# Adding up the squares of eleven norms on GpSimd before TensorE sums them

### What is the reference?

```python
def rmsnorm(x, g):
    xf = x.astype(jnp.float32)
    y = xf * lax.rsqrt(jnp.mean(xf * xf, axis=-1, keepdims=True) + EPS)
    return (y * g.astype(jnp.float32)).astype(x.dtype)

def first_block(x, mem, ...):
    h = rmsnorm(x, norm_mix_g[l])                                       # norm 0
    x = x + gated_branch_mixer(h, ...)
    x = x + memory_cross_attention(rmsnorm(x, norm_x_g[l]),             # norm 3
                                   rmsnorm(mem, norm_mem_g[l]), ...)    # norm 1
    x = x + hierarchical_moe(rmsnorm(x, norm_ffn_g[l]), ...)            # norm 4
    return rmsnorm(x, norm_f_g)                                         # norm 5

def second_block(x, mem, ...):
    h = rmsnorm_2(x, pre_mix_g[l])                                      # norm 6
    ...
    x = x + rmsnorm_2(mixed, post_mix_g[l])                             # norm 7
    h = rmsnorm_2(x, pre_x_g[l])                                        # norm 8
    m = rmsnorm_2(mem, mem_norm_g[l])                                   # norm 2
    x = x + rmsnorm_2(memory_cross_attention_2(h, m, ...), post_x_g[l]) # norm 9
    h = rmsnorm_2(x, pre_ffn_g[l])                                      # norm 10
    x = x + rmsnorm_2(conv_ffn(h, ...), post_ffn_g[l])                  # norm 11
    return x
```

### Which lines change?

GpSimd adds pairs of tiles onto tiles 0 and 1, two tiles (512 columns) at a time, each add waiting for the one before, and then adds tile 1 onto tile 0. TensorE sums tile 0 alone; for norms 4 and 5 it sums tiles 0 and 6, where 6 is the sum of 6 and 7; norms 7, 9 and 11 sum tile 0 and the raw tiles 6 and 7. Norm 0 stays as it was.

```diff
-def folded(k, m):
-    return 4 * k + m + 1 - sum(x < k for x in BY_COLUMNS)
+SUM_TILES = {0: (0, 2, 4, 6), 4: (0, 6), 5: (0, 6)}
+
+
+def sum_tiles(k):
+    return SUM_TILES.get(k, (0,))
+
+
+def folded(k, i=0):
+    return sum(len(sum_tiles(x)) for x in range(k)) + i + 1
...
             def stats(k, columns=False):
...
-                for m in range(4):
-                    pe.wait_ge(sq_folded, folded(k, m))
-                    last = matmul(psum[:, STAT, 0:T], ones, sq[:, 2 * m, :], m == 0, m == 3)
+                tiles = sum_tiles(k)
+                for i, c in enumerate(tiles):
+                    pe.wait_ge(sq_folded, folded(k, i))
+                    last = matmul(psum[:, STAT, 0:T], ones, sq[:, c, :], c == 0, c == tiles[-1])
                 if columns:
                     for t in range(TT):
-                        for m in range(4):
-                            last = matmul(psum[:, STAT, T + t:T + t + 1], sq[:, 2 * m, t * P:(t + 1) * P],
-                                          ones[:, 0:1], m == 0, m == 3)
+                        for c in tiles:
+                            last = matmul(psum[:, STAT, T + t:T + t + 1], sq[:, c, t * P:(t + 1) * P],
+                                          ones[:, 0:1], c == 0, c == tiles[-1])
...
             def row_stats(k):
...
-                for m in range(4):
-                    if m < 3:
-                        pe.wait_ge(sq_folded, folded(k, m))
-                    else:
+                pe.wait_ge(sq_folded, folded(k))
+                for c in (0, 6, 7):
+                    if c == 6:
                         pe.wait_ge(sq_ready, 4 * k + 4)
-                    for c in ((2 * m,) if m < 3 else (6, 7)):
-                        for t in range(TT):
-                            last = matmul(psum[:, b, T + t:T + t + 1], sq[:, c, t * P:(t + 1) * P], ones[:, 0:1],
-                                          c == 0 and t == 0, c == 7, skip_group_check=True)
+                    for t in range(TT):
+                        last = matmul(psum[:, b, T + t:T + t + 1], sq[:, c, t * P:(t + 1) * P], ones[:, 0:1],
+                                      c == 0 and t == 0, c == 7, skip_group_check=True)
...
             for t in range(TT):
-                for m in range(4):
+                for i, c in enumerate(sum_tiles(4)):
                     if t == 0:
-                        pe.wait_ge(sq_folded, 4 * 4 + m + 1)
-                    last = matmul(psum[:, STAT, T + t:T + t + 1], sq[:, 2 * m, t * P:(t + 1) * P], ones[:, 0:1],
-                                  m == 0, m == 3)
+                        pe.wait_ge(sq_folded, folded(4, i))
+                    last = matmul(psum[:, STAT, T + t:T + t + 1], sq[:, c, t * P:(t + 1) * P], ones[:, 0:1],
+                                  i == 0, i == 1)
...
-            def fold(k, m):
-
-                pool.wait_ge(sq_ready, 4 * k + m + 1)
-                nc.gpsimd.tensor_tensor(sq[:, 2 * m, :], sq[:, 2 * m, :], sq[:, 2 * m + 1, :], ALU.add).then_inc(sq_folded, 1)
-
-            for k in range(1, 7):
-                for m in range(4):
-                    fold(k, m)
-            for m in range(3):
-                fold(7, m)
...
+            added = [0]
+
+            def fold(k):
+
+                n = 3 if k in BY_COLUMNS or len(sum_tiles(k)) > 1 else 4
+                pool.wait_ge(sq_ready, 4 * k + 1)
+                for m in range(1, n):
+                    pool.wait_ge(sq_ready, 4 * k + m + 1)
+                    nc.gpsimd.tensor_tensor(sq[:, 0:2, :], sq[:, 0:2, :], sq[:, 2 * m:2 * m + 2, :],
+                                            ALU.add).then_inc(sq_added, 1)
+                    added[0] += 1
+                    pool.wait_ge(sq_added, added[0])
+                nc.gpsimd.tensor_tensor(sq[:, 0, :], sq[:, 0, :], sq[:, 1, :], ALU.add).then_inc(sq_folded, 1)
+                if len(sum_tiles(k)) > 1:
+                    pool.wait_ge(sq_ready, 4 * k + 4)
+                    nc.gpsimd.tensor_tensor(sq[:, 6, :], sq[:, 6, :], sq[:, 7, :], ALU.add).then_inc(sq_folded, 1)
+
+            for k in range(1, 12):
+                fold(k)
...
```

More of the change, by code:

```diff
@@ L442, in build @@
         sq_folded = sem("sq_folded")
+        sq_added = sem("sq_added")
         stats_done = sem("stats_done")
@@ L2274, in _ @@
             dve.wait_ge(logits_done, 1)
-            dve.wait_ge(sq_folded, 4 * 4 + 1)
+            dve.wait_ge(sq_folded, folded(4))
             v.tensor_copy(logits[0:20, :], psum[0:20, 6, 0:T]).then_inc(logits_ready, 1)
```

### Where does the old version spend its time?

One profiled execution on the slowest core, in us unless ns is written; L12 is line 12 of the kernel. 1 busy time (PEld: TensorE's weight loads), 2 busy tenths in 40 slices (PEclk: granted clock), 3 DMA queues, 4 the chain that ended last, 5 costly groups with the idle time before them and its releaser, 6 DMA issues. The chain is left out here.

```text
span 1056.2 us, 17363 instructions
## 1 busy us (share of the span) xinstructions
PE 1018.8 (96%) x6916; PEld 942.9 (89%) x6916; DVE 738.7 (70%) x1126; ACT 515.1 (49%) x742; POOL 38.8 (4%) x49
## 2 busy tenths in 40 slices
PE   6999999999999989999999999999999999999996
PEld 6999998989989868888789999886998889999996
DVE  5699778459646677878859578765375369787874
ACT  3445542314533276767754535453554455454553
POOL 0001001000001000000003000000110110000000
PEclk9999999999998889999999999999999999999998
DMA  7855534446510378978863434022443236555531
GB/s 281 312 177 176 186 121 140 169 154 218 188 66 1 120 237 281 337 275 289 309 223 120 154 121 164 22 81 79 141 163 118 80 130 202 187 185 173 197 120 40
DMA packets 48883, 177.90 MB, mean 168 GB/s; under 512 B 5424, under 2 KB 5680, under 8 KB 48560
## 3 DMA queue, kind: packets, MB, share of 16 engines
q1 hardware_dynamic: 47808, 173.04, 47.6%
q10 hardware_dynamic: 1008, 3.94, 1.0%
HBM read 175.91 MB, written 1.05 MB: 168 GB/s over the span
## 5 line engine op out<-in xcount | busy, mean ns | idle before, releaser
L1497 ACT CAST wh<-raw 128x1024 fp32r<-128x1024 f32 x288 | 300.1, 1050 | 312.1 <-PE psum L661 272.6
L1940 DVE TENSOR_TENSOR wl<-raw,wh 128x1024 fp32r<-128x1024 f32 x288 | 344.8, 1230 | 88.8 <-ACT wh L1497 85.8
L661 PE MATMUL psum<-xh,wh 128*128 128x256 f32 x968 | 277.1, 286 | 1.5 <-DVE xl L1978 0.8
L661 PE MATMUL psum<-xl,wh 128*128 128x256 f32 x968 | 273.8, 283 | 0.0
L661 PE MATMUL psum<-xh,wl 128*128 128x256 f32 x968 | 273.8, 283 | 0.0
L661 PEld LDWEIGHTS psum<-xh,wh 128*128 128x128 f32 x968 | 185.6, 192 | 4.0 <-DVE xl L1978 2.0
L661 PEld LDWEIGHTS psum<-xl,wh 128*128 128x128 f32 x968 | 185.7, 192 | 0.3
L661 PEld LDWEIGHTS psum<-xh,wl 128*128 128x128 f32 x968 | 185.7, 192 | 0.0
L661 PE MATMUL psum<-wh,slots 128*128 128x512 f32 x320 | 103.4, 396 | 3.0 <-DVE wl L1940 3.0
L661 PEld LDWEIGHTS psum<-wh,slots 128*128 128x128 f32 x320 | 61.2, 191 | 16.0 <-issue 3.2
L1909 POOL TENSOR_TENSOR sq<-sq 128x256 f32<-128x256 f32 x41 | 38.1, 942 | 1005.6 <-ACT sq L1427 1005.6
(11 more groups left out here) (253 smaller groups left out, 1656.7 us busy)
## 6 DMA issues: line engine op xcount, KB each, us to landing
raw<-stream_in SPq DMA_DIRECT2D x326, 512.0 KB, 4.5
memn<-mem_t_in ACTq DMA_DIRECT2D x2, 1024.0 KB, 9.3
xT<-x_t_in SPq DMA_DIRECT2D x2, 512.0 KB, 5.0
out_t<-xT SPq DMA_DIRECT2D x4, 256.0 KB, 2.1
const<-const_in ACTq DMA_DIRECT2D x1, 581.0 KB, 3.6
mask<-mask_in ACTq DMA_DIRECT2D x1, 512.0 KB, 14.5
vm<-moe_in ACTq DMA_DIRECT2D x1, 402.5 KB, 4.1
small<-small_in ACTq DMA_DIRECT2D x1, 223.5 KB, 4.8
```

Source lines behind the costliest of these rows:

```text
L661: return nc.tensor.matmul(out, w, x, start=start, stop=stop, **kw)
L1497: nc.scalar.copy(wh[:, SLOT[c], :], raw[:, c % RAW, :]).then_inc(hi_ready, 1)
L1940: return v.tensor_tensor(out, a, b, op)
```

### What were the times without the change?

| what | value |
|---|---|
| time, median of 3 runs | 1057.92 us (1057.32 to 1058.51) |
| the profiled execution's own time | 1058.12 us |
| its span in the profile | 1056.2 us |
| mean granted TensorE clock | 0.979 of full speed |
| TensorE matmuls busy | 1018.8 us (96%) |
| VectorE busy | 738.7 us (70%) |
| ScalarE busy | 515.1 us (49%) |
| GpSimd busy | 38.8 us (4%), 41 adds of `sq` at 942 ns mean |
| HBM, mean over the span | 168 GB/s |

### Did it help?

The kernel now needs 0.68% less time.

The changed kernel takes 1050.62 us (median of four runs, 1050.37 to 1051.29) against 1057.85 us before: a ratio of 0.9932 (95% interval 0.9915 to 0.995), 7.2 us less. The forecast was 1050.0 us, between 1047.0 and 1054.0.

A forecast was written before the change was run, and what follows sets the result against it. TensorE, busy 96% of the span, was taken to bound the kernel nearly everywhere the change acts. Terms -7.7 - 1.4 - 0.9 - 0.9 + 0 + 2.2 gave -8.7 us; less a 0.7 us allowance, 1050.0 us, range 1047.0 to 1054.0.

The forecast's parts named there:

- The removed records: Sums of norms 1 to 4 and 6 to 10: records leaving TensorE's queue save their time almost one for one, 10.9 us.
- six full sums: Norms 1, 2, 3, 6, 8 and 10: each loses six records, about 1.3 us, in all 7.7 us.
- the columns of norms 6 and 4: Sums by columns: norm 6 loses 12 of 16 records, 1.4 us; norm 4 loses 8 of 16, 0.9 us.
- norms 7 and 9: Each loses 8 of 20 column records but must wait for the last square: 0.45 us saved each.
- its rival: Projections: weight splitting on ScalarE and VectorE paces them, freed slots turn idle, waits stay: about 1061 us; chance of slower 0.03.
- The wait at the end: Norm 11: the chain of adds delivers its tile at 1047.2, twelve records follow to 1048.7 instead of 1046.5: 2.2 us later.
- Norm 5: GpSimd's adds end near 564 us instead of 561.8, so the 0.9 us saved is lost to a wait: zero.
- The allowance of 0.7 us: Taken off the gain for places where TensorE gives the time back to a wait for VectorE or ScalarE.

### Why the forecast of a gain held, and where single steps missed

The forecast was 1050.0 us, and the kernel took 1050.62. The main cause of the gain is the matmuls taken out of TensorE's queue; each shows as two records in the trace. A sum stands in that queue between projections, and TensorE is busy 96% of the span. With the matmuls of eight of the eleven sums put back, and GpSimd's long adds kept, the kernel took 1062.66 us instead of 1050.62 (1057.85 before the change). So without the removed records nothing is left of the gain, and the long adds are a cost. The steps of the forecast, one by one:

- **The removed records: 10.9 us foreseen, 10.5 found.** The forecast counted 7.7 us for six full sums, 1.4 and 0.9 us for the columns of norms 6 and 4, and 0.45 us each for norms 7 and 9. In the trace a full sum went from 1.89 to 0.59 us, and the columns of norm 4 from 1.84 to 0.95 us. Norms 7 and 9 gave 0.38 and 0.39 us, with a wait of 0.34 and 0.35 us for the last square in front of their raw tiles. The forecast named as its rival that the splitting of weights on ScalarE and VectorE paces the projections and the freed slots turn into idle time, for about 1061 us. That did not come about: from the sum of norm 1 to the root of norm 4, 4.5 of the 4.8 us counted for these four norms were found.
- **The wait at the end: 2.2 us foreseen, 3.3 found.** That the chain of adds on GpSimd would hold the last sum back was right: with that norm alone put back the kernel took 1047.47 us, 3.15 us less. The term was mis-sized by the sum behind the wait. Its twelve records were taken at 0.12 us each, about 1.5 us. With the matmuls of eight other sums put back they did take 1.47 us, and then the stretch from first square to root was 2.06 us longer than before (6.42 against 4.36), close to the forecast. In the changed kernel they took 2.69 us: TensorE stood idle for 2.91 us, and its mean granted clock, 1.00 from 1033 to 1035 us, was 0.50 from 1037 to 1039 us, that is 1.2 instead of 2.4 GHz. The same idle time stood before the 1.47 us, at a clock of 1.00, so why the clock fell in one kernel and not in the other is open.
- **Norm 5: nothing foreseen, 0.84 us lost.** The forecast set the saved matmuls against a wait and called it even. It counted three long steps and the second tile, over 7.7 us after the first square; the chain is two long and two short adds, and ended 8.2 us after it (551.84 to 560.02). TensorE waited for it twice, 0.30 and 0.90 us. The two short adds took 1.60 and 1.70 us beside VectorE's work, where such an add takes 0.72 us at the end of the kernel. With that norm put back, the stretch from its squares to its root fell from 8.98 to 8.14 us.
- **Norm 6: a step that the forecast did not have, 1.1 us lost.** It asked only whether a sum would have to wait for GpSimd, and the sum of norm 6 did not. But the longer adds of this norm slow VectorE, which makes the inputs of the projections ahead of that sum: two low parts took 1.90 instead of 1.36 us, TensorE waited 0.80 us for them, twice, and its waits for VectorE in this stretch grew from 0.77 to 2.05 us. With short adds for this norm alone the stretch between the root of norm 5 and the sum of norm 6 fell from 20.50 to 19.33 us. The VectorE operation that started 0.12 us behind a GpSimd add ended 1.09 us after it, and such a subtraction takes 1.22 us when undisturbed: it took 2.32 us, so it lost 1.10 us, nearly all of the 1.23 us that the add still ran. By "Who interferes with whom" of the page "SBUF — State Buffer" in the Trainium skill, a VectorE instruction with two inputs in SBUF contends with a GpSimd instruction that reads SBUF, and what they contend for is an exclusive lock. These rows agree.
- **The allowance of 0.7 us** for waits for VectorE and ScalarE had the right sign and was too small for the loss of this kind at norm 6 (1.1 us); the loss at norm 5 was a wait for GpSimd, which it did not cover.
- **The clock: not foreseen, 2.7 us gained in this pair of traces.** In the 10 us behind the root of norm 7 the granted clock was 0.83 before and 1.00 after the change, behind norm 9 it was 0.66 and 0.83, and the same projections took 1.4 and 1.2 us less. The shorter sums alone don't bring it: with norm 5 alone put back, and norms 7 and 9 short, the clock was 0.83 and 0.66 as before the change. In that kernel five runs lay between 1048.57 and 1052.96 us, the fastest at a mean granted clock of 0.984 and the slowest at 0.977. Other runs of the kernel before had means from 0.979 to 0.983, and one at 0.983 took 1058.08 us, so this part of the gain is shown for the two traces and not for the medians. Why the changed kernel met fewer low stretches is not settled.

So the main mechanism was right, and that the time came within a microsecond is partly luck, as misses cancel: 10.5 us of records, less 5.25 us for waits and slowed work (2.2 of them foreseen as a term, 0.7 as an allowance), 2.7 us from the clock that nobody counted on, and 0.3 us lost elsewhere give the 7.6 us between the two spans. Without the clock's share the time would have been about 1053.3 us, an estimate from these numbers.

### What carries over to other kernels?

In this kernel small sums between large products cost TensorE nearly their full time in its queue, so adding tiles elsewhere first paid, even on an engine that takes longer for it, where the result is wanted long after its input. Where the sum follows its input at once, as in the last norm, a chain of adds is all latency: leave that place alone (here that made 1047.47 of 1050.62 us). When work is moved to an idle engine, look not only at when its result is wanted but at which other engine's operations get slower beside it, and who waits for those.

### What did the runs show of the hardware that was not expected?

- An add of 128x512 float32 on GpSimd took 1.31 us undisturbed (2.62 us for two at the end of the kernel), one of 128x256 0.72 us. Beside VectorE's subtractions the latter took 1.60 and 1.70 us.
- TensorE's granted clock in the 10 us behind the root of norm 7 was 1.00 in the changed kernel and 0.83 in the one with norm 5 put back, whose sums there are the same, and the stretch to the next sum took 19.73 and 21.18 us. Behind norm 9 it was 0.83 and 0.66, with 18.53 and 19.28 us. As five runs of one kernel lay 4.4 us apart, differences of one or two microseconds are read here from the timelines, not from the times.
